# Expert layer in blocks of 32 rows in four column groups of TensorE, sorted rows turned once and kept in SBUF

**Trace summary.** How to read it: one execution, slowest core, us unless ns; L and a number is a source line. 1 busy time by engine, 2 the same in 40 slices (tenths; PEclk the granted TensorE clock), 3 DMA queues, 4 the chain that set the end, 5 groups by cost and what they waited for, 6 DMA issues and landing times.

```text
span 2315.0 us, 21250 instructions
## 1 busy us (share of the span) xinstructions
PE 1992.4 (86%) x7534; PEld 1224.9 (53%) x7535; DVE 630.2 (27%) x1122; ACT 350.0 (15%) x616; POOL 278.6 (12%) x246
## 2 busy tenths in 40 slices
PE   6998877898786788899998778579999999999993
PEld 3336553675676687678735553534444444444441
DVE  1014521146746444231203311511010111111113
ACT  1002332022111011111001220101111111111111
POOL 0110000000078881000000000100000000000002
PEclk9997788999777787799998779589999999999996
DMA  4671025410102334122114021738888888888874
GB/s 152 228 236 57 0 76 180 124 69 1 26 14 96 100 98 146 57 91 73 37 37 145 1 74 54 277 148 296 329 297 320 313 302 320 300 327 295 325 294 146
DMA packets 99466, 373.98 MB, mean 162 GB/s; under 512 B 14572, under 2 KB 29572, under 8 KB 79940
## 3 DMA queue, kind: packets, MB, share of 16 engines
q1 hardware_dynamic: 82356, 282.16, 34.5%
q0 software_dynamic: 17040, 90.86, 11.0%
HBM read 343.17 MB, written 73.66 MB: 180 GB/s over the span
## 4 chain that ended last, share of the span: by engine, by line
PE 73%; DVE 15%; DMA 6%; issue 3%; ACT 2%; POOL 0%; PEld 0%; DVEq 0%; SPq 0%; POOLq 0%; ACTq 0%; PEldq 0%
PE bank L1090 19%; PE bank L1103 10%; DVE arena L1324 9%; PE bank L580 7%; PE bank L884 5%; PE bank L933 5%; PE bank L706 4%; DMA arena<-in_cache_swa_w 3%; PE bank L814 2%; PE bank L917 2%; DVE arena L1327 2%; DVE arena L1333 1%; PE bank L1072 1%; PE bank L964 1%; DMA arena<-in_cache_mem_kv 1%
## 5 line engine op out<-in xcount | busy, mean ns | idle before, releaser
L1090 PE MATMUL bank<-arena 128*128 128x512 f32 x1024 | 450.3, 596 | 9.4 <-issue 7.3
L1090 PEld LDWEIGHTS bank<-arena 128*128 128x128 f32 x1024 | 192.7, 190 | 264.7 <-issue 262.3
L1113 ACT ACTIVATE arena<-bank 128x512 f32<-128x512 f32 (+9 forms) x281 | 133.8, 476 | 841.4 <-PE bank L814 188.8
L1103 PE MATMUL bank<-arena 128*128 128x512 f32 x512 | 228.3, 598 | 22.0 <-ACT arena L1307 22.0
L1324 DVE TENSOR_TENSOR arena<-arena 128x192 f32<-128x192 f32 (+14 forms) x158 | 150.5, 952 | 198.9 <-ACTq L1142 107.6
L1863 POOL TENSOR_TENSOR arena<-arena 128x2048 f32<-128x2048 f32 (+6 forms) x76 | 176.0, 2316 | 5.8
L1103 PEld LDWEIGHTS bank<-arena 128*128 128x128 f32 x512 | 94.1, 189 | 137.3 <-issue 107.7
L580 PE MATMUL bank<-arena 128*128 128x512 f32 (+3 forms) x400 | 159.0, 555 | 2.2 <-DVEq L1337 1.3
L1324 DVE TENSOR_TENSOR arena<-bank,arena 128x512 f32<-128x512 f32 (+5 forms) x199 | 91.5, 460 | 233.7 <-PE bank L917 103.1
L1832 DVE TENSOR_TENSOR arena<-arena,bank 128x512 f32<-128x512 f32 x32 | 22.0, 688 | 437.2 <-PE bank L1090 437.2
L1333 DVE COPY arena<-bank 128x512 f32<-128x512 f32 (+12 forms) x102 | 51.5, 505 | 267.8 <-PE bank L567 33.6
(11 more groups left out here) (177 smaller groups left out, 1900.8 us busy)
## 6 DMA issues: line engine op xcount, KB each, us to landing
arena<-in_w_exp_gate SPq DMA_DIRECT2D x64, 1024.0 KB, 6.3
arena<-in_w_exp_up SPq DMA_DIRECT2D x64, 1024.0 KB, 7.1
arena<-in_w_exp_down SPq DMA_DIRECT2D x64, 1024.0 KB, 6.8
out_s_cache<-in_cache_swa_w POOLq DMA_DIRECT2D x16, 2044.0 KB, 13.4
scratch_expert_rows<-arena POOLq DMA_DIRECT2D x33, 512.0 KB, 8.3
arena<-scratch_rows_by_expert POOLq DMA_DIRECT2D x33, 512.0 KB, 9.6
arena<-in_cache_swa_w SPq DMA_DIRECT2D x32, 512.0 KB, 3.6
arena<-in_w_in SPq DMA_DIRECT2D x7, 2048.0 KB, 11.1
```

What stands on the lines that cost most here:

```text
L1090: last = mm(dst, x_e[:, kt, :], w[:, kt, :], start=kt == 0, stop=kt == KT - 1)
L1103: last = mm(d_ps[c], h_t[:, k, :], wd[s][:, k, c * 512:(c + 1) * 512], start=k == 0, stop=k == 3)
L1113: line.do(nc.scalar.activation(out, in_, func, **kw), sem)
```

**Starting point.**

| | us |
|---|---|
| median of 3 runs (2309.99 to 2314.49) | 2313.25 |
| the profiled execution, as timed | 2316.52 |
| span of its profile | 2315.0 |
| first expert product to the last copy of a result | 1520.6 to 2278.0 |

**Computes.**

```python
def block_fn(args):
    tok, e = args
    xb = x_pad[tok]
    h = jax.nn.silu(xb @ w_gate[e]) * (xb @ w_up[e])
    return (h @ w_down[e]).astype(jnp.float32)
```

**Modification.** Blocks have 32 rows instead of 128 (`BLK`), so the table has 67 entries. The array of TensorE is used as four groups of 32 columns: each of the four products that follow one another takes the same 32 rows (`x_e[:, kt, :]`) as stationary operand in another column group, and writes another 32 partitions of the same PSUM bank. Group q computes columns 128q to 128q+127 of gate and, in the same product, of up (256 columns, since both weights lie in one buffer `wgu`). So gate and up give a 128 x 256 result, silu and multiply work on 128 x 128, one transpose turns h, and down is 4 slices x 4 groups of 256 columns.

The sorted rows are read back from HBM once, in nine tiles on ACT's queue, turned by PE and kept in SBUF (`xs_t`); a block's `x_e` is a DVE copy from there. ACT alone copies the down result and issues the block's write of 128 KB itself, in pieces of 1 KB; the write of one block has to land before the next block's copy. PE now waits for the copy of the block before, ahead of down, since there is one bank for down. The padding rows are not written to HBM any more.

SP issues an expert's gate and up (2 MB each) as soon as the last gate/up product that used the buffer is done, and down (2 MB) as soon as the last down product is. Each buffer has a semaphore of its own, and SP waits for no landing.

```diff
-BLK = P
+BLK = 32
...
+        wgu = [view(ring_at, 2, KT * FF), view(Z, 2, KT * FF)]
+        xs_t = view(E0, KT, ROWS + BLK)
...
+        x_e = view(E1, KT, BLK)
+        h_sg, h_b, h_t = view(E1 + 256, P), view(E1 + 384, P), view(E1 + 512, 4, BLK)
+        y_b = view(E1 + 640, 256)
...
+        x_rows = [view(x_at + D * n, D) for n in range(4)]
+        XTILES = [(i, min(P, ROWS - i)) for i in range(0, ROWS, P)]
...
-        g_ps, u_ps, x_ps, h_ps, d_ps = banks[0], banks[1], banks[2:4], banks[4], banks[5:7]
+        g_ps, h_ps, d_ps = banks[4], banks[5], banks[6]
...
-            def load_expert(e, s, started):
-
...
+            def load_gate_up(e, s):
+                for w, src in ((wg, eg), (wu, eu)):
                     src = src[e] if isinstance(e, int) else src[bass.ds(e, 1)][0]
...
+                    sp.dma_start(w[s], src).then_inc(wgu_in[s], 16)
+
+            def load_down(e, s):
+                src = ed[e] if isinstance(e, int) else ed[bass.ds(e, 1)][0]
+                sp.dma_start(wd[s], src).then_inc(wd_in[s], 16)
 
             for s in range(2):
-                load_expert(s, s, s > 0)
+                load_gate_up(s, s)
+                load_down(s, s)
             sp.wait_ge(N["tab_ready"], 1)
             with sp.Fori(1, NE // 2) as j:
                 for s in range(2):
                     begun = sp.value_load(tab_of(FIRST, 2 * j + s - 1), min_val=1, max_val=ALLBLK)
-                    sp.wait_ge(N["y_ready"], 2 * begun)
+                    sp.wait_ge(N["g_full"], begun)
                     sp.sem_inc(N["seen"], 1)
-                    load_expert(2 * j + s, s, True)
+                    load_gate_up(2 * j + s, s)
+                    sp.wait_ge(N["y_ready"], begun)
+                    sp.sem_inc(N["seen"], 1)
+                    load_down(2 * j + s, s)
...
-            def turn_block():
...
-            turn_block()
+            pe.wait_ge(vm.freed, vm.put)
+            for i, (t0, n) in enumerate(XTILES):
+                pe.wait_ge(rows_in[i % 4], 16 * (i // 4 + 1))
+                turn_rows(x_rows[i % 4], n)
+                pe.wait_ge(vm.filled, vm.put)
+                pe.sem_inc(N["xb_used"], 1)
             with pe.Fori(0, NE // 2) as jj:
                 table = [(pe.value_load(tab_of(FIRST, 2 * jj + s), min_val=0, max_val=ALLBLK),
                           pe.value_load(tab_of(COUNT, 2 * jj + s), min_val=1, max_val=MAXBLK)) for s in range(2)]
                 for s in range(2):
                     first, blocks = table[s]
-                    for q in range(2):
-                        pe.wait_ge(w_in_sem[q], 48 * (2 * jj + s + 1))
+                    pe.wait_ge(wgu_in[s], 32 * jj + 32)
                     pe.sem_inc(N["seen"], 1)
                     with pe.Fori(0, blocks) as m:
                         n = pe.snap(first + m)
                         pe.wait_ge(N["xe_ready"], n + 1)
-                        for dst, w, full in ((g_ps, wg[s], N["g_full"]), (u_ps, wu[s], N["u_full"])):
-                            for kt in range(KT):
-                                last = mm(dst, x_e[:, kt, :], w[:, kt, :], start=kt == 0, stop=kt == KT - 1)
-                            last.then_inc(full, 1)
-                        pe.wait_ge(N["xb_in"], 16 * n + 32)
                         pe.sem_inc(N["seen"], 1)
-                        turn_block()
+                        for kt in range(KT):
+                            for q in range(4):
+                                c = kt * FF + q * P
+                                last = mm(g_ps[32 * q:32 * q + 32, 0:256].rearrange("p (a b) -> p a b", b=P), x_e[:, kt, :],
+                                          wgu[s][:, :, c:c + P], start=kt == 0, stop=kt == KT - 1, tile_position=(0, 32 * q))
+                        last.then_inc(N["g_full"], 1)
+                        pe.wait_ge(wd_in[s], 16 * jj + 16)
                         pe.wait_ge(N["h_done"], n + 1)
                         pe.sem_inc(N["seen"], 1)
+                        pe.transpose(h_ps[:, 0:P], h_b, ident).then_inc(N["ht_full"], 1)
+                        pe.wait_ge(N["y_taken_a"], n + 1)
+                        pe.wait_ge(N["ht_done"], n + 1)
+                        pe.sem_inc(N["seen"], 1)
                         for k in range(4):
-                            last = pe.transpose(h_ps[:, k * BLK:(k + 1) * BLK], h_b[:, k * P:(k + 1) * P], ident)
-                        last.then_inc(N["ht_full"], 1)
-                        pe.wait_ge(N["ht_done"], n + 1)
-                        for c in range(2):
-                            for k in range(4):
-                                last = mm(d_ps[c], h_t[:, k, :], wd[s][:, k, c * 512:(c + 1) * 512], start=k == 0, stop=k == 3)
-                            last.then_inc(N["y_ready"], 1)
+                            for q in range(4):
+                                last = mm(d_ps[32 * q:32 * q + 32, 0:256], h_t[:, k, :], wd[s][:, k, 256 * q:256 * q + 256],
+                                          start=k == 0, stop=k == 3, tile_position=(0, 32 * q))
+                        last.then_inc(N["y_ready"], 1)
...
+            act.wait_ge(N["scattered"], 16 * 2 * len(TILES))
+            for i, (t0, n) in enumerate(XTILES):
+                if i >= 4:
+                    act.wait_ge(N["xb_used"], i - 3)
+                act.dma_start(x_rows[i % 4][0:n], xs_d[t0:t0 + n, :]).then_inc(rows_in[i % 4], 16)
+
             act.wait_ge(N["tab_ready"], 1)
+            act.sem_inc(N["y_taken_a"], 1)
             total = act.value_load(tab_i[0:1, TOTAL:TOTAL + 1], min_val=NE, max_val=ALLBLK)
             with act.Fori(0, total) as n:
+                row = act.value_load(tab_of(ROW, n), min_val=0, max_val=ROWS)
                 act.wait_ge(N["g_full"], n + 1)
-                nc.scalar.activation(h_sg, g_ps, ACT.Silu).then_inc(N["silu_done"], 1)
+                nc.scalar.activation(h_sg, g_ps[:, 0:P], ACT.Silu).then_inc(N["silu_done"], 1)
                 act.wait_ge(N["ht_full"], n + 1)
-                nc.scalar.activation(h_t, h_ps.rearrange("p (a b) -> p a b", b=BLK), ACT.Copy).then_inc(N["ht_done"], 1)
-                act.wait_ge(N["yb_out"], 16 * n + 16)
-                act.wait_ge(N["y_ready"], 2 * n + 1)
-                nc.scalar.activation(y_b[:, 0:512], d_ps[0], ACT.Copy).then_inc(N["y_taken_a"], 1)
+                nc.scalar.activation(h_t, h_ps[:, 0:P].rearrange("p (a b) -> p a b", b=BLK), ACT.Copy).then_inc(N["ht_done"], 1)
+                act.wait_ge(N["yb_out"], 16 * n)
+                act.wait_ge(N["y_ready"], n + 1)
+                nc.scalar.activation(y_b, d_ps[:, 0:256], ACT.Copy).then_inc(N["y_taken_a"], 1)
+                act.wait_ge(N["y_taken_a"], n + 2)
+                act.sem_inc(N["seen"], 1)
+                dst = ys_d[bass.ds(row, BLK), :].rearrange("r (q c) -> q r c", q=4)
+                act.dma_start(dst, y_b).then_inc(N["yb_out"], 16)
...
-            def take_block():
...
             dve.wait_ge(N["scattered"], 16 * 2 * len(TILES))
-            dve.wait_ge(N["xb_used"], 1)
-            take_block()
+            line.do(V.memset(xs_t[:, :, ROWS:ROWS + BLK], 0.0))
+            for t0, n in XTILES:
+                turned(xs_t, t0, n, 3)
+
+            def next_rows(row):
+                V.tensor_copy(x_e, xs_t[:, :, bass.ds(row, BLK)]).then_inc(N["xe_ready"], 1)
+
+            next_rows(dve.value_load(tab_of(ROW, 0), min_val=0, max_val=ROWS))
             total = dve.value_load(tab_i[0:1, TOTAL:TOTAL + 1], min_val=NE, max_val=ALLBLK)
             with dve.Fori(0, total) as n:
+                ahead = dve.value_load(tab_of(ROW, n + 1), min_val=0, max_val=ROWS)
                 dve.wait_ge(N["silu_done"], n + 1)
-                dve.wait_ge(N["u_full"], n + 1)
-                V.tensor_tensor(h_b, h_sg, u_ps, ALU.mult).then_inc(N["h_done"], 1)
-                dve.wait_ge(N["xb_used"], n + 2)
-                take_block()
-                dve.wait_ge(N["yb_out"], 16 * n + 16)
-                dve.wait_ge(N["y_ready"], 2 * n + 2)
-                V.tensor_copy(y_b[:, 512:1024], d_ps[1]).then_inc(N["y_taken_v"], 1)
+                dve.sem_inc(N["seen"], 1)
+                V.tensor_tensor(h_b, h_sg, g_ps[:, P:2 * P], ALU.mult).then_inc(N["h_done"], 1)
+                next_rows(ahead)
...
-            line.do(G.memset(xb, 0.0))
-            pool.dma_start(xs_d[ROWS:ROWS + BLK, :], xb).then_inc(N["pad_out"], 16)
-            pool.dma_start(ys_d[ROWS:ROWS + BLK, :], xb).then_inc(N["yb_out"], 16)
...
-            with pool.Fori(0, total) as n:
...
+            pool.wait_ge(N["yb_out"], 16 * total)
```

More of the change, by code:

```diff
@@ new lines, in build @@
+        xs_t = view(E0, KT, ROWS + BLK)
+        lg = view(E0 + 5120, 5, 36)
+        r_grp, r_max = view(E0 + 5300, 5, 8), view(E0 + 5340, 5, 8)
+        r_idx = view(E0 + 5380, 5, 8).bitcast(U32)
+        r_num, r_exp = view(E0 + 5420, 5, 2), view(E0 + 5430, 5, 5)
+        r_in, r_off = view(E0 + 5456, 5, NE), view(E0 + 5616, 5, NE)
```

(28 more changed lines are left out.)

63 lines of the change are left out of this document (7 added, 56 removed).

**Estimate beforehand.** PE was taken to bound the kernel, at 23.7 us a block; after the change, mainly the weights. 1558.7 to expert 2's load + 515 loads + 10.5 + 37.0 = 2121.2 us span, about 2120 us timed; range 2055 to 2240.

**Outcome.** Run time went down by 5.3%.

The changed kernel takes 2193.3 us, median of four runs (2172.5 to 2203.0); the kernel before took 2311.6 us in the same series. The ratio is 0.947, 95% interval 0.943 to 0.951 (the two medians alone give 0.949): 5.3% less, where 8.4% less had been forecast. The time lies inside the range. It does not lie at the forecast of 2120 us but at the rival *write on few engines*, which was put at "2140 to 2255 us, about 2190" with a chance of 0.22. The profiled execution was timed at 2202.95 us, span 2201.1, the slowest of the four.

The account below looks back on a forecast made before the run.

Parts of the forecast that it names:

- write on few engines: Rival: only four of sixteen DMA engines carry a block's write; 2140 to 2255 us, about 2190; chance 0.22.
- What bounds the kernel: Expert layer before: PE sets the pace at 23.7 us a block, with an expert's weights next at 16.8 us.
- Gate, up and down: Products of a block: four column groups cost as much as one; 3.65 us gate and up, 1.9 us down.
- a block's chain: One block from products through silu, transpose and hand-overs: 7.4 us, ACT's work after the last product just hidden.
- The 9.7 us for a block halfway between the levels of the clock: Expert layer: blocks slowed by PE's idling, two of them 19.3 us; adds 28 us to the loads.
- Start: Ahead of the layer: larger table 3.7 us, read-back and turning of rows; first product 1538.8, expert 2's load 1558.7.
- 40 us: Before expert 2's load: queue of weights empty this long after the first two experts landed, the one new stall.
- Weights: Expert loads at 400 GB/s: 15.7 us an expert plus 0.5 for writes, 16.2; 30 experts 487 us.
- End: After the last down weights land: one down, one block and a copy, 10.5 us, then 37 us to the end.
- Full rate: Rival: the queue of weights holds 425 GB/s, 30 experts 458 us; 2063 us in all; chance 0.17.
- The low clock: Rival in the expert layer: PE stays at a clock of 0.50 all through; chance 0.11.
- The write behind the weights: Rival: a block's write lands after all weights asked for, 28 us a landing; 3000 us in all; chance 0.04.

Follow-up runs that it names:

- experiment 7: Kernel before, with only its loads changed: all six parts of an expert asked for at once; 2316.8 us, ratio 1.004.
- experiment 1: Changed kernel with the outer dimension of the block write's target 128 instead of 4, rows in wrong order; 2077.4 us, ratio 0.893 to before.
- experiment 5: Changed kernel with each block written as four 32-row writes in the right order, issued by POOL instead of ACT; 2077.0 us, ratio 0.902.
- experiment 3: Changed kernel with each load in the loop, from expert 2 on, cut to 64 KB; 2035.9 us, one run.
- experiment 8: Changed kernel with the block's write in another order, outer dimension 8 with 16 pieces each; 2151.4 us, one run.
- experiment 9: Changed kernel with the block's write in another order, outer dimension 2 with 64 pieces each; 2303.4 us, one run.
- experiment 4: Changed kernel with gate and up cut to two of eight slices, down to two of four; 2188.2 us, one run.
- experiment 6: Changed kernel with two buffers for the block's write, its 4 x 32 shape kept, each block writing rows of its own; 2100.7 us, ratio 0.913.

**Why the prediction was right or wrong.**

Its steps against the profiled execution, in us:

| step | forecast | after |
| --- | --- | --- |
| ahead of the routing's first MAX8 | 1477.1 | 1485.5 |
| from there to the first product | 61.7 | 61.2 |
| to the load of expert 2 | 19.9 | 13.3 |
| 30 experts' loads, to the last landing | 515 | 577.7 |
| to the last copy | 10.5 | 26.9 |
| to the end | 37.0 | 36.6 |
| span | 2121.2 | 2201.1 |

**What bounds the kernel.** Right: PE did, and relaxing the loads alone gave nothing (experiment 7). With PE's work cut, the stream of weights is the next limit, as forecast, but only once the write is spread (experiments 1 and 5); as changed, the wait for a write stood between.

**Gate, up and down; a block's chain.** Right in size: 3.66 and 1.93 us for 3.65 and 1.9; 7.68 for 7.4, with ACT some 0.7 us late for its silu in the last blocks, where the forecast had it "just" hidden. The starts on a pair were 2.5 us in experiment 3 and 2.2 after the change, not 1.5. But this chain, 7.4 us, has no term for the landing that the next copy waits for. The landing stood in two rivals (0.22 and 0.04), and in the sum at nothing, with no row of such a write to say so. The 9.7 us for a block halfway between the levels of the clock, from which the sum has its 28 us, are the author's estimate: no run shows it. Measured are 7.68 us between two copies that wait for no write, and 8.9 on average at a granted clock of 0.91 (experiment 3).

**Start.** The scatters came 3.4 us later than before, counted from MAX8 (forecast 3.7), and from the issue of the last scatter to the first product it is 26.8 us (before 12.5, from 1508.14 to 1520.59; the forecast's terms make it 26.9). The load of expert 2 was asked for 6.6 us sooner than forecast: the granted clock from 1546 to 1560 was 0.80, not the 0.5 to 0.6 that the forecast took there. The time without loads ahead of it is longer than the "40 us" of the prediction and hardly new: no weights were on their way from 1490.7 to 1559.9, 69 us, and before the change it was 60 (1487.2 to 1547.0). No term of the sum rests on that. The 8.4 us ahead of the routing belong to no step.

**Weights.** Here the forecast failed, in two opposite ways. The term "16.2; 30 experts 487 us", with 28 us for the clock, was too high for a write that spreads: 465 us in experiment 1, since the queue holds 420 GB/s, not 400, and at a granted clock of 0.89 the blocks stay under the stream. The same step took for granted that the write counts by its bytes alone, 0.5 us for an expert. It counts by its shape: the same bytes took 126 us more with an outer dimension of 4 than with 128 (experiment 1). Four arrivals a write speak for four engines, each with 0.444 MB for an expert (an estimate from the sizes), and a landing of mostly 11 to 18 us is what the next copy waits for. 577.7 - 465.2 = 112.5 us went there.

**End.** "One down, one block and a copy": 10.5 us. It was 26.9, as PE still had three blocks to do after that down, and not one, for the same reason; with the spread write POOL's step came 17.5 us after the last landing instead of 31.4.

**Rivals.** *Write on few engines* named what the runs bear out. That four engines carry such a write was a supposition; the arrivals, four for each write here and 16, 8 and 2 in experiments 1, 8 and 9, agree with it. That its time came out, too (2190; 2193 measured), is in part luck: it is the middle between 534 us, the bytes alone, and 650, a wait of 13 us in every block. The weights took 577.7, and only 30 copies waited. Its 25 GB/s an engine were an estimate, the forecast's 400 GB/s over sixteen, where experiment 1 has 26; its 13 us for a landing had no row behind them, and the median of the 50 landings here is 12.6. It should have had the larger chance: nothing in the trace spoke against it, whereas the forecast rested on the rows of a 128-partition write. *Full rate* is what experiments 1 and 5 reach (2077 each, forecast 2063). The low clock, in the chances with 0.11, had PE at 0.50 all through. It fell with experiments 3 and 4: the granted clock was 0.91 over the blocks alone, and with the products cut short, at 0.57, only 15 of 609 us went. A low clock does stretch the products (gate and up 6.01 us at 0.60, 3.66 at 1.00). *The write behind the weights* came in part: a landing is 3.3 us alone and mostly 11 to 18 beside the stream, but it was never the 25 us and more that all bytes asked for would need, except with two engines; in experiment 1, where the queue of weights is never empty, it was 6 to 10. So a write on ACT's queue did not wait for all that SP had asked for. A landing of 14 us was to be where the change turns into a loss. That sum wants it in all 50 blocks; here it was reached in 14, and the time still fell.

**What to carry to other kernels.**

Look at the outer dimension of every transfer's target, small ones above all: a write with 3% of the layer's bytes set the pace here, because its outer dimension was 4 and the next step waited for its landing (with 128 instead of 4 the stretch was 482.7 us for 609.1). When a block becomes three times shorter, everything that each turn of the loop waits for must be counted again per turn (50 of 7.7 us instead of 32 of 23.7). And read a wait against the limit beside it: 167 us of waiting for writes cost next to nothing where the stream was full, while 269 us of it cost some 80 where it was not.

**What the runs showed of the hardware.**

A write of 128 KB with an outer dimension of 2, 4, 8 and 128 lands alone in 4.8, 3.3, 2.6 and 1.7 us (experiment 9, after, experiments 8 and 1), and beside the weights in 9 to 30, 11 to 18, 9 to 15 and 6 to 10 us in most blocks. Its semaphore gets 2, 4 and 8 arrivals at the landing (in the median within 0.1, 0.2 and 0.3 us) behind one 1.1 to 1.3 us after the issue; with 128 it gets 16.

The issue of one write cost ACT 1.05 us with the 4 x 32 target, 0.35 us with the linear one, and 0.32 us for each of the four 32-row writes; POOL needs 0.50 us for each of these.

The start of the routing moves by more than the differences at stake, though no experiment edits the mixer or the memory attention ahead of it: MAX8 at 1477.1 us before, 1485.5 after, 1459.0 in experiment 6, 1491.7 in experiment 4. The kernel before, from its profile:

```profile
1477.07 0.44 DVE L1751 MAX8 arena<-arena 128x8 f32<-128x8 f32 x5
```

and experiments 6 and 4:

```profile
1459.00 0.44 DVE L1772 MAX8 arena<-arena 128x8 f32<-128x8 f32 x5
```

```profile
1491.73 0.44 DVE L1769 MAX8 arena<-arena 128x8 f32<-128x8 f32 x5
```

From MAX8 to the end it is 715.6 us after, 837.9 before, 590.3 and 593.2 in experiments 1 and 5. That is why the stretches, not the totals, decide between versions 20 us apart. The drift is there before the expert layer: SP asks for the first part of `in_cache_mem_kv` at 1246.3 us before, 1256.4 after, 1229.3 in experiment 6. Where it comes from stays open.
